# Chunked attention: query tiles issued in skewed order, with two probability buffers

### What does this kernel compute?

```python
CHUNK = 64; N_PAST_CHUNKS = 8; ATTN_HEADS = 16; ATTN_HEAD_DIM = 64
def one_chunk(args):                       # one 64-frame chunk of queries, 9 chunks of keys
    n, qc = args
    kb = lax.dynamic_slice_in_dim(k_pad, n * CHUNK, BAND, axis=1)
    vb = lax.dynamic_slice_in_dim(v_pad, n * CHUNK, BAND, axis=1)
    s = jnp.einsum('bthd,bjhd->bhtj', qc, kb).astype(jnp.float32) * scale + bias
    valid = band_pos >= (N_PAST_CHUNKS - n) * CHUNK
    s = jnp.where(valid, s, -jnp.inf)
    p = jax.nn.softmax(s, axis=-1).astype(vb.dtype)
    return jnp.einsum('bhtj,bjhd->bthd', p, vb)
...
o_a = _rmsnorm(o_a, attn_gain.reshape(ATTN_HEADS, ATTN_HEAD_DIM)).reshape(B, T, ATTN_WIDTH)
```

### What was edited?

The tile's work is cut into three functions: scores and Exp (`att_scores`), the product with V and the norm (`att_pv`), and the transpose with its copy (`att_tr`). Tile T's scores are issued first, then the product and the norm of tile T-1, then the transpose of tile T-2. `pT` and the normed output `onba` have two buffers each, chosen by T % 2. After the eight tiles of a group, the three calls left over are issued. The arithmetic and the number of instructions of each tile stay the same. `...` marks the rest of the old body, whose lines stand again in the three functions.

```diff
--- before.py
+++ after.py
@@ -497,7 +497,8 @@
         vaug = alloc(es_b1, [128, 12, 4, 65], BF16)
         btab = alloc(es_b1, [128, 4, 640], F32)
         qT = alloc(es_b1, [128, 2, 512], BF16)
-        pT = alloc(es_b1, [128, 4, 640], BF16)
+        pT = [alloc(es_b1, [128, 4, 640], BF16) for i in range(2)]
+        onba = [alloc(es_b1, [128, 256], BF16) for i in range(2)]
         sS = [alloc(es_b1, [128, 512], F32) for i in range(2)]
         o_sb = alloc(es_b1, [128, 4, 64], F32)
         o_sq = alloc(es_b1, [128, 4, 64], F32)
@@ -531,6 +532,60 @@
                        [kvkey, "hT.%d.%d" % (T, kc)], [bkey])
                 ACT(vaug[:, T - 4, :, 0:64], bank[:, 0:256].rearrange("p (h d) -> p h d", h=4), AF.Identity,
                     [bkey, "valid"], ["vaug.%d" % (T - 4)], scale=valid[:, T:T + 1])
+            def att_scores(T, ti):
+                pb = T % 2
+                for h in range(4):
+                    pr, hf = h // 2, h % 2
+                    sbank = ps[2 + h % 2]
+                    skey = "psS%d" % (h % 2)
+                    for jb in range(5):
+                        off = (T - 8 + jb) * 128
+                        tgk = 1 + off // 512
+                        if jb < 4:
+                            o_, wk = sbank[:, jb * 128:(jb + 1) * 128], skey
+                        else:
+                            o_, wk = ps[4 if hf == 0 else 6][:, pr * 128:(pr + 1) * 128], "psB%d" % hf
+                        MM(o_, kT[hf * 64:(hf + 1) * 64, pr, off:off + 128],
+                           qT[hf * 64:(hf + 1) * 64, pr, ti * 128:(ti + 1) * 128], True, True,
+                           ["kT.%d.%d" % (pr, tgk), "qT.%d" % pr], [wk])
+                    TT(sS[h % 2][:], sbank[:, 0:512], btab[:, h, 0:512], ALU.add, [skey, "btab"], ["sS%d" % (h % 2)])
+                    ACT(pT[pb][:, h, 0:512], sS[h % 2][:], AF.Exp, ["sS%d" % (h % 2)], ["pT%d.%d" % (pb, h)])
+                for hf in range(2):
+                    TT(sS[hf][:, 0:256].rearrange("p (h t) -> p h t", h=2),
+                       ps[4 if hf == 0 else 6][:, 0:256].rearrange("p (h t) -> p h t", h=2),
+                       btab[:, hf:4:2, 512:640], ALU.add, ["psB%d" % hf, "btab"], ["sS%d" % hf])
+                    ACT(pT[pb][:, hf:4:2, 512:640], sS[hf][:, 0:256].rearrange("p (h t) -> p h t", h=2), AF.Exp,
+                        ["sS%d" % hf], ["pTb%d.%d" % (pb, hf), "pTb%d.%d" % (pb, hf + 2)])
+
+            def att_pv(T):
+                pb = T % 2
+                for h in range(4):
+                    for jb in range(5):
+                        MM(ps[5][:, h * 65:(h + 1) * 65], pT[pb][:, h, jb * 128:(jb + 1) * 128], vaug[:, T - 8 + jb, h, :],
+                           jb == 0, jb == 4,
+                           ["pT%d.%d" % (pb, h), "pTb%d.%d" % (pb, h), "vaug.%d" % (T - 8 + jb), "vaug1.%d" % (T - 8 + jb)],
+                           ["psO"])
+                pso = ps[5][:, 0:260].rearrange("p (h d) -> p h d", h=4)
+                OP("dve", lambda e, pso=pso: e.reciprocal(out=sm4[:, 0:4], in_=pso[:, :, 64]), ["psO"], ["sm4a"])
+                TT(o_sb, pso[:, :, 0:64], sm4[:, 0:4].unsqueeze(2).to_broadcast([128, 4, 64]), ALU.mult,
+                   ["psO", "sm4a"], ["o_sb"])
+                TT(o_sq, o_sb, o_sb, ALU.mult, ["o_sb"], ["o_sq"])
+                OP("dve", lambda e: e.tensor_reduce(out=sm4[:, 4:8], in_=o_sq, axis=AX.X, op=ALU.add), ["o_sq"], ["sm4b"])
+                ACT(sm4[:, 8:12], sm4[:, 4:8], AF.Sqrt, ["sm4b", "epst"], ["sm4c"], scale=1.0 / 64, bias=epst[:, 0:1])
+                OP("dve", lambda e: e.reciprocal(out=sm4[:, 12:16], in_=sm4[:, 8:12]), ["sm4c"], ["sm4d"])
+                TT(o_sb, o_sb, sm4[:, 12:16].unsqueeze(2).to_broadcast([128, 4, 64]), ALU.mult, ["o_sb", "sm4d"], ["o_sb"])
+                TT(onba[pb].rearrange("p (h d) -> p h d", h=4), o_sb,
+                   attn_t[:, ga * 256:(ga + 1) * 256].rearrange("p (h d) -> p h d", h=4), ALU.mult,
+                   ["o_sb", "attn_t"], ["onba%d" % pb])
+
+            def att_tr(T):
+                pb = T % 2
+                for pr in range(2):
+                    TR(psT[:, pr * 128:(pr + 1) * 128], onba[pb][:, pr * 128:(pr + 1) * 128], ident_b[:],
+                       ["onba%d" % pb, "ident_b"], ["psT"])
+                COPY("act", oT[:, ga * 2:ga * 2 + 2, (T - 8) * 128:(T - 7) * 128],
+                     psT[:, 0:256].rearrange("p (a t) -> p a t", a=2), ["psT"], ["oT.%d.%d" % (ga, T - 8)])
+
             for tq in range(2):
                 for pr in range(2):
                     bank, bkey = proj_bank()
@@ -541,50 +596,14 @@
                     ACT(qT[:, pr, :], bank[:, 0:512], AF.Copy, [bkey], ["qT.%d" % pr], scale=0.125)
                 for ti in range(4):
                     T = 8 + tq * 4 + ti
-                    for h in range(4):
-                        pr, hf = h // 2, h % 2
-                        sbank = ps[2 + h % 2]
...
-                       ["o_sb", "attn_t"], ["onb"])
-                    for pr in range(2):
-                        TR(psT[:, pr * 128:(pr + 1) * 128], onb[:, pr * 128:(pr + 1) * 128], ident_b[:],
-                           ["onb", "ident_b"], ["psT"])
-                    COPY("act", oT[:, ga * 2:ga * 2 + 2, (T - 8) * 128:(T - 7) * 128],
-                         psT[:, 0:256].rearrange("p (a t) -> p a t", a=2), ["psT"], ["oT.%d.%d" % (ga, T - 8)])
+                    att_scores(T, ti)
+                    if T - 1 >= 8:
+                        att_pv(T - 1)
+                    if T - 2 >= 8:
+                        att_tr(T - 2)
+            att_pv(15)
+            att_tr(14)
+            att_tr(15)
         P.barrier()
 
         if stop_after == "B1":
```

More of the change, by code:

```diff
@@ L579, in build_program @@
-                    TT(o_sb, o_sb, sm4[:, 12:16].unsqueeze(2).to_broadcast([128, 4, 64]), ALU.mult, ["o_sb", "sm4d"], ["o_sb"])
-                    TT(onb[:].rearrange("p (h d) -> p h d", h=4), o_sb,
-                       attn_t[:, ga * 256:(ga + 1) * 256].rearrange("p (h d) -> p h d", h=4), ALU.mult,
-                       ["o_sb", "attn_t"], ["onb"])
-                    for pr in range(2):
-                        TR(psT[:, pr * 128:(pr + 1) * 128], onb[:, pr * 128:(pr + 1) * 128], ident_b[:],
-                           ["onb", "ident_b"], ["psT"])
```

### Where does the old version spend its time?

One profiled execution on the slowest core, in us unless ns is written; L12 is line 12 of the kernel. 1 busy time (PEld: TensorE's weight loads), 2 busy tenths in 40 slices (PEclk: granted clock), 3 DMA queues, 4 the chain that ended last, 5 costly groups with the idle time before them and its releaser, 6 DMA issues.

```text
span 3199.6 us, 47392 instructions; the slowest of 8 cores (3135.1 to 3199.6 us)
## 1 busy us (share of the span) xinstructions
PE 2034.3 (64%) x13376; PEld 1200.5 (38%) x13376; DVE 899.6 (28%) x1931; ACT 858.5 (27%) x1615; POOL 592.8 (19%) x687
## 2 busy tenths in 40 slices
PE   0133363636455477666767890499999996788870
PEld 0132342424233233232423440344444443676760
DVE  0042303232323334343434339401011011111117
ACT  0032314343434446464645302510000001000002
POOL 2111210010101000000000006424444432111206
PEclk9999996767676677797978895599999998898995
DMA  9999962121222222031211342969898874657634
GB/s 149 166 188 183 176 82 29 25 27 30 22 35 27 27 27 27 10 29 16 27 27 27 57 102 118 93 52 80 74 78 76 76 68 75 90 89 112 112 88 176
DMA packets 381844, 237.97 MB, mean 74 GB/s; under 512 B 193040, under 2 KB 369552, under 8 KB 375952
## 3 DMA queue, kind: packets, MB, share of 16 engines
q0 software_dynamic: 350592, 157.33, 45.4%
q1 hardware_dynamic: 30992, 77.61, 7.7%
HBM read 367.01 MB, written 25.17 MB: 123 GB/s over the span
## 4 chain that ended last, share of the span: by engine, by line
PE 54%; DMA 15%; ACT 10%; DVE 9%; issue 8%; POOL 1%; another core or an unknown queue 0%; DVEq 0%; POOLq 0%; ACTq 0%; SPq 0%
PE pp_ps L305 52%; DMA sb_ringbuf<-w_ada 7%; ACT sb_a L318 6%; DVE sb_a L321 5%; DMA sb_a<-zscr 4%; ACT L318 3%; DMA sb_ringbuf<-w_f 1%; PE pp_ps L308 1%; DMA sb_ringbuf<-w_in 1%; DVE sb_st L395 1%; POOL sb_ringbuf L337 1%; PE pp_psT L308 1%; DVE sb_a L636 1%; DVE sb_a L329 1%; ACT sb_Sbf L318 1%
## 5 line engine op out<-in xcount | busy, mean ns | idle before, releaser
L305 PE MATMUL pp_ps<-sb_a,sb_ringbuf 128*128 128x512 bf16 x4224 | 979.1, 396 | 17.0 <-DMA sb_ringbuf<-w_in 14.1
L305 PE MATMUL pp_ps<-sb_ringbuf,sb_a 128*128 128x256 bf16 (+1 forms) x5120 | 720.1, 304 | 81.7 <-DVE sb_tmpy L321 44.5
L305 PEld LDWEIGHTS pp_ps<-sb_a,sb_ringbuf 128*128 128x128 bf16 x4224 | 428.4, 102 | 554.9 <-issue 108.0
L305 PEld LDWEIGHTS pp_ps<-sb_ringbuf,sb_a 128*128 128x128 bf16 x5120 | 511.9, 101 | 269.9 <-issue 110.7
L337 POOL DMA_DIRECT2D sb_ringbuf<-w_f x440 | 326.1, 812 | 701.2 <-PE pp_ps L305 607.8
L318 ACT ACT_TABLE_LOAD x173 | 222.0, 1283 | 847.2 <-DVE sb_mv L397 421.0
L305 PE MATMUL pp_ps<-sb_a 64*128 64x128 bf16 (+2 forms) x1664 | 152.4, 253 | 252.9 <-ACT sb_a L318 201.7
L321 DVE TENSOR_TENSOR sb_a<-sb_a,pp_ps 128x256 f32<-128x256 f32 (+1 forms) x216 | 114.3, 529 | 643.2 <-PE pp_ps L305 634.2
L337 POOL DMA_DIRECT2D sb_ringbuf<-w_in x112 | 83.1, 775 | 1078.3 <-PE pp_ps L305 1039.2
L318 ACT ACTIVATE sb_a<-pp_ps 128x512 f32<-128x512 f32 (+2 forms) x184 | 103.3, 561 | 643.5 <-PE pp_ps L305 642.9
L305 PEld LDWEIGHTS pp_ps<-sb_a 64*128 64x128 bf16 (+1 forms) x1664 | 104.1, 117 | 313.0 <-issue 300.9
(11 more groups left out here) (64 smaller groups left out, 974.8 us busy)
## 6 DMA issues: line engine op xcount, KB each, us to landing
sb_ringbuf<-w_ada POOLq DMA_DIRECT2D x96, 512.0 KB, 24.0
sb_ringbuf<-w_f POOLq DMA_DIRECT2D x352, 128.0 KB, 9.4
sb_ringbuf<-w_in POOLq DMA_DIRECT2D x112, 256.0 KB, 12.4
sb_ringbuf<-w_f POOLq DMA_DIRECT2D x88, 256.0 KB, 19.2
sb_a<-xs SPq DMA_DIRECT2D x16, 1024.0 KB, 12.5
zscr<-sb_a SPq DMA_DIRECT2D x16, 1024.0 KB, 5.0
sb_a<-zscr SPq DMA_DIRECT2D x16, 1024.0 KB, 18.4
sb_ringbuf<-w_o POOLq DMA_DIRECT2D x16, 512.0 KB, 12.3
```

Source lines behind the costliest of these rows:

```text
L305: return P.op("pe", lambda e: e.matmul(out, lhsT, rhs, start=start, stop=stop), reads, writes)
```

### How fast was the old version?

| what | value |
|---|---|
| time, median of 2 runs | 3263.33 us (3197.6 to 3329.06) |
| time of the profiled execution | 3201.11 us |
| span of its slowest core | 3199.6 us (cores: 3135.1 to 3199.6) |
| TensorE (PE) busy | 2034.3 us, 64% |
| VectorE (DVE) busy | 899.6 us, 28% |
| ScalarE (ACT) busy | 858.5 us, 27% |
| ScalarE table loads (ACT_TABLE_LOAD), whole kernel | 173, 1283 ns each, 222.0 us |
| transposes of `onb` on TensorE | 64; idle before them 163.2 us, ended by VectorE writing `onb` |
| window 490 to 545 us (attention tiles) | PE busy 21.72 us, DVE 20.79 us, ACT 23.35 us; granted TensorE clock 0.56 |
| window 420 to 465 us (K and V projection) | PE busy 34.93 us; granted TensorE clock 1.00 |

### What happened to the run time?

The kernel now needs 4.2% less time.

| | before | after |
|---|---|---|
| median of all runs | 3193.84 us (3168.72 to 3359.28, 10 runs) | 3065.82 us (3036.2 to 3198.91, 11 runs) |
| profiled execution | 3201.11 us | 3060.38 us |
| ratio after / before | | 0.9579, 95% interval 0.9537 to 0.9622 |

The change made the kernel faster by 4.2%. The ratio leaves disturbed executions out, so it differs a little from the quotient of the two medians.

The account below looks back on a forecast made before the run. No engine full; attention engines wait in a ring, VectorE always in it. Groups shrink from 113.2 to 86.2 us, 108 us over four: 3201 - 108 = 3093, predicted as 3100 us, 8 in 10 between 3065 and 3165.

Parts of the forecast that it names:

- the mechanism: Attention tiles: putting off product and transpose removes VectorE's two TensorE waits per tile, 1.80 us and 1.16 us.
- the sum: One attention group after the change: 6.0 + 6 x 10.5 + 13.5 + 3.7 = 86.2 us, against 113.2 before.
- the steady tile: Attention tile after the change: 13.24 - 1.7 - 1.1 = 10.5 us, both TensorE waits gone.
- the tile over the second Q projection: About 9 us of projection run beside the previous tile's 5 us norm: about 13.5 us instead of 21.9.
- two loads in every tile: Attention tiles: two table loads per tile remain, as does the 1.83 us wait for the Sqrt and its load.
- the first tile: Tile 8, opening the group without a norm: 6.0 us, from 495.02 to 500.47 and an Exp's end.
- 7 us of the gain were held back: Whole kernel: a little taken off for table loads and colliding buffers, from 3093 us to a forecast of 3100.
- the group's last norm: End of a group: 3.7 us, less a table load of 1.28, since the Sqrt's table is still there.
- The way to the other side: Long matmul stages: denser TensorE work costs granted clock, 6% on 2034 us, ending near 3215 us; slower: 0.03.

### Why was the prediction right in its mechanism and too small in its sizes?

The forecast was 3100 us, 108 us less by its sum, with a range from 3065 to 3165; the kernel now takes 0.9579 of its time before, and its profiled execution took 3060.38 us instead of 3201.11, below the range (the median of all its runs, 3065.82, lies at the range's lower edge). The direction and the mechanism held. What failed is the size of the sum's terms: it gave a group of eight tiles 86.2 us, where the four groups took 80.4, 81.5, 80.9 and 80.8. In the first group 2.5 of the 5.8 us too much are the steady tile, forecast at 10.5 us and measured at 9.98; 1.4 are the tile over the second Q projection, 13.5 against 12.14; 1.2 are a table load in the second tile, where the sum kept two loads in every tile and the trace has one; 0.65 are the first tile; the rest is a slip of 0.15. A further 7 us of the gain were held back for losses that no run shows.

**The main cause.** The attention stage, from the first bias add of the first tile to the last normed output of the last, went from 607.3 to 479.4 us. These 128.0 us are nearly all of the gain. They come mainly from three waits of VectorE for TensorE. The wait before the first reciprocal of the norm, 1.80 us, stood in all 32 tiles and came to 57.9 us; the wait between a norm and the next tile's bias add, 1.16 us, stood in 24 and came to 28.2 us; after the change both are nothing. The wait at the second Q projection of each group fell from 38.6 to 8.5 us in all, because the projection now runs beside VectorE's work for the tiles before. That makes 116.2 of the 128.0 us; eight table loads of 1.28 us that fell away, about 10 us, make most of the rest. Run in pieces:

| order and buffers | first bias add, us | last norm ends, us | stage, us | steady tile, us |
|---|---|---|---|---|
| kernel before | 482.00 | 1089.31 | 607.3 | 13.24 |
| second buffers alone, old order | 479.62 | 1082.81 | 603.2 | 13.06 |
| transpose alone put off | 480.29 | 1028.83 | 548.5 | 11.82 |
| product and norm alone put off | 481.56 | 1022.77 | 541.2 | 11.2 to 11.4 |
| both, finished before the second Q projection | 476.96 | 981.85 | 504.9 | 9.98 |
| the change | 474.32 | 953.67 | 479.4 | 9.98 |

A steady tile of 13.06 us loses 1.24 us by the transpose put off and 1.7 to 1.9 us by the product put off, together 2.9 to 3.1, where the change takes 3.08. So the two waits are paid one by one. In the stage, against the second buffers alone, the transpose put off takes 54.7 us away and the product put off 62.0 us, 116.7 together, where the change takes 123.8 (603.2 - 479.4). The second Q projection belongs to the transpose's part: in the first group VectorE waits there 9.58 us with the second buffers alone, 3.55 us with the transpose alone put off, 10.43 us with the product alone, and 2.07 us with the change. The two lost table loads per group belong to the product's part: that run has 165 of them, and the run with the transpose alone put off has all 173.

**Steady tiles: forecast 10.5 us, measured 9.98.** The sum took 1.7 and 1.1 us off 13.24 for waits of 1.80 and 1.16 us, and so left a little time between one instruction and the next, 0.10 and 0.06 us. After, nothing is left of it: the reciprocal starts 0.35 us behind the start of a bias add of 0.42 us, and the next bias add 0.34 us behind the start of the norm's last product, of 0.42 us. The piece from the last bias add to the reciprocal shrank by 1.88 us, the piece from that reciprocal to the next bias add by 1.26. The remaining 0.12 us is bias adds and Exps that follow each other a little faster, which the second buffers show by themselves. With the rounding this made 1.6 us for the three steady tiles of a group, 0.5 in its second tile and 0.5 in its last. The third tile took 10.63 us, 0.13 more than the forecast; why was not looked into.

**First two tiles of a group: forecast 16.5 us, measured 14.15 (474.32 to 488.47).** The step that failed is that two table loads per tile remain. The first tile has no norm between its Exps and those of the second, so the second tile's first Exp finds its table there. The first tile took 5.35 us (474.32 to 479.67), where the sum had 6.0; the second took 8.80, where it had 10.5. Of these 1.70 us, 0.5 is that of every steady tile, and the other 1.2 is by what the second tile is shorter than a steady one: the missing load of 1.28 us. ScalarE, after, in these two tiles and the third:

```profile
475.08 1.28 ACT L318 ACT_TABLE_LOAD   x1 [0.58 <-DVE sb_a L321]
...
479.75 0.42 ACT L318 ACTIVATE sb_a<-sb_a 128x256 bf16<-128x256 f32 x1 [0.18 <-DVE sb_a L321]
480.45 1.23 ACT L318 ACTIVATE sb_a<-sb_a 128x512 bf16<-128x512 f32 x2 [0.29 <-DVE sb_a L321]
...
485.62 1.28 ACT L318 ACT_TABLE_LOAD   x1 [1.24 <-DVE sb_sm L573]
...
489.56 1.28 ACT L318 ACT_TABLE_LOAD   x1 [2.35 <-PE pp_ps L305]
```

The Exp at 480.45 has no table load before it; the loads stand at 475.08, 485.62 and 489.56. That is one of the two loads per group that the profile lacks now. The other was foreseen: the group's last norm waits 0.55 us for its Sqrt instead of 1.83, since no Exp stands in between. The Trainium skill ("ScalarE: Activation LUTs", section "What ACT_TABLE_LOAD costs") gives 1283 ns for a load, as the rows here do, and about 1380 ns of drain on top; the wait that lost its load became shorter by 1.28 us, so that no drain of that size shows here, where ScalarE sat idle for 1.24 us ahead of the Sqrt's load at 485.62.

**The tile over the second Q projection: forecast 13.5 us, measured 12.14 (499.10 to 511.24).** TensorE, after:

```profile
502.25 0.41 PE L308 MATMUL pp_psT<-sb_ident_b,sb_a 128*128 128x128 bf16 x2
502.44 8.37 PE L305 MATMUL pp_ps<-sb_a,sb_ringbuf 128*128 128x512 bf16 x32
```

TensorE began the projection at 502.44, behind a transpose that did not wait. It ran beside the bias adds, Exps and norm that VectorE and ScalarE were at until 509.17, and left 2.07 us of waiting. The forecast counted only the 5 us norm as its cover, and not the bias adds and Exps ahead of it. The projection's 32 matmuls also took less than before, 8.37 against 9.06 us.

**The sum.** By these terms the first group took 14.15 + 10.63 + 12.14 + 9.99 + 9.98 + 9.98 + 13.53 = 80.4 us instead of 86.2: 5.8 us less. The slip of 0.15 us: the group's last norm, 4.83 us less a load of 1.28, makes 3.55 us, as measured, and not 3.7. With the other three groups the sum was 21.2 us too long. The projections between the groups took 2.4 us more than before, so that the stage lost 128.0 us and not 130.3. Two more steps went the same way as the groups. About 7 us of the gain were held back for table loads and buffers that collide; no run shows such a loss. And the start was one profiled execution at 3201 us, while the kernel before has a median of 3193.84 us over ten runs. The 12.8 us by which the two profiled executions differ outside the attention lie within the 50 us and more by which the cores of one execution differ there; as far as the record shows, that part of the time is chance.

**The way to the other side did not come.** The fear was that denser TensorE work would cost granted clock in the long matmul stages; the 6% put on it came from no row. Behind the attention the granted clock is 0.88 in both kernels for the 1,472 us that follow the recurrence's first masked product, and 0.83 against 0.82 in the last 509 us. Nor did the gain come from a higher clock in the tiles: in a steady tile the granted clock is 0.50 before and after, the lower of its two levels (1.2 GHz), and over the first group 0.57 before and 0.58 after.

### What carries over to other kernels?

Where no engine is full and the engines wait for each other in a ring, find the engine that every step of the ring comes back to, and read in its timeline what each of its waits is for; in this kernel each wait whose work could be issued a tile earlier or later was worth its own length, and the two halves of the skew, the product put off and the transpose put off, paid separately. Both consumers that block an in-order engine have to be moved: with the product put off and the transpose left right behind its norm, TensorE stood idle for 7.63 us at the transpose, and VectorE waited 1.16 to 1.28 us for the next scores. Count the first and last tile of a loop by themselves, since a table load can be missing there.

### What did the runs show of the hardware?

VectorE starts an instruction that depends on nothing recent before the one ahead has ended: 0.34 us after the start of a product of 0.42 us (540.85 to 541.19 after), while a dependent one starts 0.53 us after it (540.32 to 540.85). The forecast had not counted on it: for the two waits it took 1.70 and 1.10 us off a tile, where 1.88 and 1.26 fell away. These 0.34 us are the larger part of the 0.52 us by which a steady tile beat it. The Trainium skill ("VectorE: DVE Perf Modes", section "The DRAIN you can't avoid") says that an operation not held back starts before the pipeline of the one ahead has emptied; the trace agrees.

A second buffer for the probabilities and for the normed output, with the old order, made a tile 0.18 us shorter (13.06 against 13.24), in three pieces of about 0.06 us: before the second pair of bias adds, before the third, and before the reciprocal. Before the change each Exp wrote over a buffer that TensorE had just read; whether the added wait for that is what costs the 0.06 us was not tried and stays open.
